# The convolution's reach over a tile's beginning moved from GpSimd to VectorE

**Profiler page.** One profiled execution on the slowest core, in us unless ns is written; L12 is line 12 of the kernel. 1 busy time (PEld: TensorE's weight loads), 2 busy tenths in 40 slices (PEclk: granted clock), 3 DMA queues, 4 the chain that ended last, 5 costly groups with the idle time before them and its releaser, 6 DMA issues.

```text
span 994.0 us, 20335 instructions; the slowest of 8 cores (990.4 to 994.0 us)
## 1 busy us (share of the span) xinstructions
PE 948.3 (95%) x4592; PEld 440.2 (44%) x4684; DVE 814.0 (82%) x1172; ACT 708.6 (71%) x1203; POOL 511.5 (51%) x773
## 2 busy tenths in 40 slices
PE   6999898989999999999999999999999999999996
PEld 3444343434444444444444444444444444444442
DVE  3588788878789888988888978988879988887856
ACT  5687768776577767877777777767777776777643
POOL 4356666654365563524554755565555455334542
PEclk9999999999999999999999999999999999999998
DMA  9979999966569657666766748667565664655344
GB/s 229 210 149 167 204 221 202 253 189 165 155 171 261 165 160 205 186 171 173 198 173 153 216 146 218 162 179 189 150 196 163 168 152 135 157 169 162 124 128 135
DMA packets 144887, 176.66 MB, mean 178 GB/s; under 512 B 79361, under 2 KB 83969, under 8 KB 144770
## 3 DMA queue, kind: packets, MB, share of 16 engines
q1 hardware_dynamic: 136706, 160.67, 58.0%
q0 software_dynamic: 8064, 14.68, 10.5%
HBM read 143.50 MB, written 29.12 MB: 174 GB/s over the span
## 4 chain that ended last, share of the span: by engine, by line
PE 69%; DVE 10%; issue 8%; ACT 7%; DMA 3%; POOL 1%; SPq 1%; DVEq 0%; ACTq 0%; POOLq 0%
PE psum L649 43%; PE psum L704 10%; PE psum L714 10%; PE psum L724 3%; DVE wk L950 2%; DMA wr<-w_in 1%; ACT wk L809 1%; DMA xs<-xp 1%; DVE ub L925 1%; ACT L809 1%; DVE wk L1033 1%; PE psum L679 1%; PE psum L691 1%; ACT L817 1%; PE psum L681 1%
## 5 line engine op out<-in xcount | busy, mean ns | idle before, releaser
L649 PE MATMUL psum<-ut,wr 128*128 128x512 bf16 x2755 | 633.8, 380 | 16.4 <-DMA wr<-w_in 4.4
L649 PEld LDWEIGHTS psum<-ut,wr 128*128 128x128 bf16 x2816 | 272.7, 98 | 340.2 <-issue 23.1
L950 DVE SCALAR_TENSOR_TENSOR wk<-psum,cvec,wk 128x511 f32<-128x511 f32 (+2 forms) x192 | 143.6, 748 | 21.3 <-ACT convh L770 2.2
L714 PE MATMUL psum<-wpg,u2t 128*128 128x512 bf16 x519 | 118.5, 379 | 0.5
L704 PE MATMUL psum<-wout,mg 128*128 128x512 bf16 x498 | 114.7, 379 | 4.5 <-POOL mg L1224 3.6
L1241 POOL TENSOR_TENSOR xrt<-xrt 128x1024 f32<-128x1024 f32 x29 | 65.1, 2245 | 97.9 <-DVE xrt L1062 97.9
L1190 POOL TENSOR_TENSOR mg<-wk 128x512 bf16<-128x512 f32 x64 | 94.8, 1481 | 10.9 <-PE psum L704 10.7
L1224 POOL TENSOR_TENSOR mg<-mg,wk 128x512 bf16<-128x512 bf16 x64 | 76.9, 1201 | 43.6 <-DVE wk L1040 42.7
L842 ACT ACTIVATE wk<-psum 128x512 f32<-128x512 f32 x64 | 38.1, 595 | 69.6 <-PE psum L649 58.1
L764 ACT ACTIVATE wk<-psum,cvec 128x512 f32<-128x512 f32 x64 | 49.8, 778 | 45.2 <-PE psum L649 25.0
L714 PEld LDWEIGHTS psum<-wpg,u2t 128*128 128x128 bf16 x528 | 51.5, 98 | 61.3
(11 more groups left out here) (160 smaller groups left out, 1484.5 us busy)
## 6 DMA issues: line engine op xcount, KB each, us to landing
wr<-win_bf SPq DMA_DIRECT2D x264, 256.0 KB, 3.4
xrt<-xp SPq DMA_DIRECT2D x32, 512.0 KB, 4.6
xs<-xp SPq DMA_DIRECT2D x30, 512.0 KB, 5.4
yp<-xrt SPq DMA_DIRECT2D x28, 512.0 KB, 3.3
wr<-w_in POOLq DMA_DIRECT2D x44, 256.0 KB, 8.4
win_bf<-wr SPq DMA_DIRECT2D x44, 256.0 KB, 7.6
xrt<-w_ple_gate SPq DMA_DIRECT2D x8, 512.0 KB, 8.2
p<-pp SPq DMA_DIRECT2D x32, 128.0 KB, 4.2
```

The costliest lines, as they stand in the source:

```text
L649: mm = pe.matmul(b[:, 0:N], lhsT=wv[:, kc, :], rhs=ut_v[:, kc, :], start=(kc == 0), stop=(kc == 7))
L714: mm = pe.matmul(b, lhsT=u2t_v[:, kc, :], rhs=wpg_v[:, kc, hf * 512:(hf + 1) * 512], start=(kc == 0), stop=(kc == 7))
L950: dve.scalar_tensor_tensor(out=acc[:, j:N], in0=bank("xl", it)[:, 0:N - j], scalar=w, in1=acc[:, j:N], op0=ALU.mult, op1=ALU.add).then_inc ...
```

**Timings so far.**

| what | value |
|---|---|
| median of 3 runs | 996.19 us (995.94 to 996.75) |
| profiled execution: time, span of the slowest core | 995.65 us, 994.0 us |
| TensorE matmuls busy | 948.3 us, 95% |
| VectorE busy | 814.0 us, 82% |
| ScalarE busy | 708.6 us, 71% |
| GpSimd busy | 511.5 us, 51% |
| chain that ended last | TensorE 69%, VectorE 10%, issue 8%, ScalarE 7% |
| TensorE waits for the merge product (GpSimd L1224) | 3.6 us in 2 waits: 1.6 at 100 to 300 us, 1.9 after 900 us |

**Computes.**

```python
proj = rmsnorm(x) @ w_in                 # xl | gl | xp | gp | ml | mp
z = concatenate([state, xl], axis=time)  # state: the 3 frames before xl
xc = sum(z[:, k:k + T] * w[k] for k in range(4)) + b
h = rg_lru(xc)                           # gates from two matmuls on xc, then a scan over time
merged = sigmoid(ml) * h * silu(gl) + sigmoid(mp) * pool_branch(xp) * silu(gp)
x = x + merged @ w_out
x = x + sigmoid(rmsnorm(x) @ w_pg) * (p @ w_ple)
y = rmsnorm(x)
```

**Patch.** The step "save" is left only for the sample tile. CONVH has two buffers per block, used in turn by odd and even tiles, and ScalarE's copy into one waits for VectorE's convolution of the tile before. VectorE now takes three small multiply-adds from the kept frames (1, 2 and 3 columns), each ahead of the long one with the same weight. HW, HC and the zeroing of HW go. Some places in the tables, and the counts of idle warming matmuls in WARM, are altered.

```diff
-           (... tgl=0.1463 ...)        # ODD, with save 1.1518, out 2.9391, smp 1.0074, atr -0.0235
+           (... tgl=0.0549 ...)        # ODD, with save 1.3158, out 2.9318, smp 0.8238, atr -0.0912
...
-WARM = dict(atr=[0, 0, 8, 11, 3, 3, 2, 2], ... pg=[0, 0, 0, 0, 1, 0, ...
+WARM = dict(atr=[0, 0, 8, 11, 3, 3, 5, 2], ... pg=[0, 0, 0, 0, 1, 2, ...
...
-    CONVH = [sb("convh%d" % c, [128, 3]) for c in range(8)]
+    CONVH = [[sb("convh%d_%d" % (c, i), [128, 3]) for i in range(2)] for c in range(8)]
...
                 if S != SAMPLE and not lasts(S):
-                    if not firsts(S):
-                        act.wait_ge(s["save"], R("save", S - 1, c))
-                    act.activation(out=CONVH[c], in_=b[:, N - 3:N], func=AF.Copy).then_inc(s["tail"], 1)
+                    if S >= 2:
+                        act.wait_ge(s["conv"], convs(S - 1, c))
+                    act.activation(out=CONVH[c][(S + 1) % 2], in_=b[:, N - 3:N], func=AF.Copy).then_inc(s["tail"], 1)
...
-                elif not firsts(S):
-                    dve.wait_ge(s["save"], R("save", S - 1, c))
-                    dve.tensor_tensor(out=acc[:, 0:3], in0=acc[:, 0:3], in1=HC[c], op=ALU.add).then_inc(s["conv"], 1)
-                    n += 1
                 for j in (1, 2, 3):
                     w = CV[:, CW + (3 - j) * 8 + c:CW + (3 - j) * 8 + c + 1]
-                    if j > 1 or S != SAMPLE and not firsts(S):
+                    if j > 1:
                         dve.wait_ge(s["conv"], n)
...
+                        if not firsts(S):
+
+                            dve.scalar_tensor_tensor(out=acc[:, 0:j], in0=CONVH[c][S % 2][:, 3 - j:3], scalar=w,
+                                                     in1=acc[:, 0:j], op0=ALU.mult, op1=ALU.add).then_inc(s["conv"], 1)
+                            n += 1
                         dve.scalar_tensor_tensor(out=acc[:, j:N], in0=bank("xl", it)[:, 0:N - j], scalar=w,
                                                  in1=acc[:, j:N], op0=ALU.mult, op1=ALU.add).then_inc(s["conv"], 1)
...
-            elif step == "save":
-
-                S, c = it
-                h, hc = CONVH[c], HC[c]
-                pool.wait_ge(s["tail"], tails[S, c])
-                pool.wait_ge(s["conv"], convs(S, c))
...
-                pool.tensor_tensor(out=HW[:, 0:3], in0=h, in1=w[:, 0:1].broadcast_to([128, 3]),
-                                   op=ALU.mult).then_inc(s["hc"], 1)
-                pool.tensor_tensor(out=HW[:, 3:5], in0=h[:, 1:3], in1=w[:, 1:2].broadcast_to([128, 2]),
-                                   op=ALU.mult).then_inc(s["hc"], 1)
-                pool.tensor_tensor(out=HW[:, 6:7], in0=h[:, 2:3], in1=w[:, 2:3], op=ALU.mult).then_inc(s["hc"], 1)
-                pool.wait_ge(s["hc"], 4 * hcs[S, c] + 3)
-                pool.tensor_tensor(out=hc, in0=HW[:, 0:3], in1=HW[:, 3:6], op=ALU.add).then_inc(s["hc"], 1)
-                pool.wait_ge(s["hc"], 4 * hcs[S, c] + 4)
-                pool.tensor_tensor(out=hc, in0=hc, in1=HW[:, 6:9], op=ALU.add).then_inc(s["save"], 1)
```

More of the change, by code:

```diff
@@ L29 @@
             tml=0.4572, sml=0.4998, gates=1.2168, tri=1.2821, exp=2.321, ti=1.7292, sqrt=2.5586, scan=2.7157,
-            out=2.6218, xphalo=0.8224, xp=0.3685, xpcopy=1.0225, win=0.9716, pl=2.009, gp=0.4619, mp=0.6519,
+            out=2.6218, xphalo=0.8224, xp=0.3685, xpcopy=1.0225, win=0.9716, pl=2.2292, gp=0.4619, mp=0.6519,
             tgp=0.6991, pg=0.7361, tmp=0.7486, smp=0.9896, spg=1.0399, add=1.0259, atr=0.2844, asq=-3.6239,
             asc=-0.1453, a2=2.3304, xcb=0.2057)
-ODD = dict(halo=-0.1214, xl=-0.0066, copy=0.0356, save=1.1518, gl=0.0033, conv=0.2148, ml=0.2853, tgl=0.1463,
+ODD = dict(halo=-0.1214, xl=-0.0066, copy=0.0356, save=1.3158, gl=0.0033, conv=0.2148, ml=0.2853, tgl=0.0549,
@@ L34 @@
            tml=0.3345, sml=0.6459, gates=1.0469, tri=1.1435, exp=1.3756, ti=1.3871, sqrt=1.6583, scan=2.4459,
-           out=2.9391, xphalo=0.5758, xp=0.8226, xpcopy=0.9192, win=1.2352, pl=1.4276, gp=0.0674, mp=0.8491,
-           tgp=0.8161, pg=1.0488, tmp=0.8496, smp=1.0074, spg=1.0572, add=1.3506, atr=-0.0235, asq=-3.5054,
+           out=2.9318, xphalo=0.5758, xp=0.8226, xpcopy=0.9192, win=1.2352, pl=1.4276, gp=0.0674, mp=0.8491,
+           tgp=0.8161, pg=1.0488, tmp=0.8496, smp=0.8238, spg=1.0572, add=1.3506, atr=-0.0912, asq=-3.5054,
@@ L37 @@
            asc=-0.8538, a2=1.3767, xcb=0.2748)
 EVEN_FIRST = dict(halo=-0.5618, xl=0.0018, copy=0.0729, save=0.1737, gl=-0.0639, conv=0.0665, ml=0.2076,
-                  tgl=0.2685, tml=0.4572, sml=0.6005, gates=1.2052, tri=1.2655, exp=2.321, ti=1.7721, sqrt=2.6735,
+                  tgl=0.2685, tml=0.4572, sml=0.6005, gates=1.2052, tri=1.3912, exp=2.321, ti=1.7721, sqrt=2.6735,
                   scan=2.6966, out=3.0058, xphalo=0.7124, xp=0.6704, xpcopy=0.7862, win=1.4173, pl=1.6557,
-                  gp=0.2277, mp=0.7044, tgp=0.6991, pg=0.8302, tmp=0.7486, smp=0.7608, spg=1.0036, add=1.4504,
+                  gp=0.2277, mp=0.7044, tgp=0.6991, pg=0.8302, tmp=0.7486, smp=0.7608, spg=1.0036, add=1.3019,
@@ L43 @@
                   atr=1.1192, asq=-3.6563, asc=0.3171, a2=2.3535, xcb=0.424)
-ODD_FIRST = dict(halo=-0.2436, xl=0.0674, copy=0.2415, save=1.508, gl=0.0998, conv=0.2148, ml=0.1911, tgl=0.1658,
+ODD_FIRST = dict(halo=-0.2436, xl=0.0674, copy=0.2415, save=1.508, gl=0.1166, conv=0.2148, ml=0.1911, tgl=0.1658,
                  tml=0.2851, sml=0.7939, gates=1.0654, tri=1.2667, exp=1.3411, ti=1.4098, sqrt=1.586, scan=2.2619,
                  out=2.7063, xphalo=0.9016, xp=0.7232, xpcopy=0.8331, win=1.2352, pl=1.6402, gp=0.2045, mp=0.8184,
-                 tgp=0.7931, pg=0.2006, tmp=0.8496, smp=0.9729, spg=1.0432, add=1.1251, atr=-0.0003, asq=-3.2427,
+                 tgp=0.7931, pg=0.2006, tmp=0.8496, smp=0.9729, spg=1.0432, add=1.1251, atr=0.0501, asq=-3.2427,
@@ L48 @@
                  asc=-1.2278, a2=1.3422, xcb=0.6036)
-OUT = dict(pb=0.6792, o=0.5879, cadd=0.6414, cast=0.8853, csq=1.065, cpow=1.7403, t=1.1566, pgm=2.3824, th=2.4169,
+OUT = dict(pb=0.6792, o=0.5879, cadd=0.6414, cast=0.8853, csq=1.065, cpow=1.9265, t=1.093, pgm=2.3824, th=2.4169,
            f=2.3834, gate=2.53, res=2.5499, ysq=2.9622, ypow=3.1639, fin=3.5446, store=3.8106)
@@ L115 @@
 C_PLACE = [(0, 17.0088, 0.5), (1, 17.9769, 0.705), (2, 18.6325, 0.606), (3, 19.2915, 0.572), (4, 20.3915, 0.966),
[6 rows of a table removed]
-LAST = len(C_PLACE) - 1
[L124 to L135, removed]
[6 rows of a table added]
+LAST = len(C_PLACE) - 1
+A_PLACE = [(-0.8363, -1.1, -0.9591), (-0.77, -0.95, -0.8738), (-0.62, -0.8616, -0.69), (-0.5, -0.66, -0.53),
+           (0.2957, -0.0023, 0), (0.42, 0.0634, 0.2), (0.62, -0.0672, 0.4365), (0.6476, 0.3576, 0.4908), (12.004,
+           11.4685, 11.9401), (13.4883, 11.4298, 12.4623), (13.9688, 12.5572, 13.8385), (15.1116, 13.5713,
+           14.1232)]
+WARM = dict(atr=[0, 0, 8, 11, 3, 3, 5, 2], xl=[3, 6], gates=[0, 0, 0, 0, 0, 0, 4, 0, 0, 0, 0, 0, 0, 0, 0, 0],
+            pg=[0, 0, 0, 0, 1, 2, 0, 0, 0, 0, 0, 0, 0, 1, 0, 0], o=[0, 0, 0, 0, 0, 0, 0, 0, 0])
+X_PLACE = [(-1.0023,), (-0.735,), (-0.7642,), (-0.7538,)]
+W_PLACE = [(-1.3776,), (-0.9908,), (-1.3309,), (-0.607,)]
 def host(S, c, per=2):
@@ L155, in plan @@
             for step, eng in L_STEPS:
-                if S == SAMPLE or step != "halo" and (step != "save" or not lasts(S)):
+                if S == SAMPLE or step not in ("halo", "save"):
                     at(t + F[step] + late, eng, step, (S, c))
@@ L382, in build_program @@
     WKTS = sb("wks", [128, 12 * 128])
-    HW = sb("hw", [128, 9])
-    HC = [sb("hc%d" % c, [128, 3]) for c in range(8)]
     XPW = sb("xpw", [128, 16 + 527])
@@ L456, in build_program @@
              "eps asq apow asc atr acp "
-             "hwz halo xl copy acc0 tail hc save gl conv ml tgl tml sml xcb gates tri exp ti a2 sqrt mul scan hst out "
+             "halo xl copy acc0 tail save gl conv ml tgl tml sml xcb gates tri exp ti a2 sqrt mul scan hst out "
              "xphalo xp xpcopy win psave pl gp mp tgp pg tmp smp spg add "
@@ L537, in build_program @@
     tails = {it: i + 1 for i, it in enumerate(it for st, it in order["act"] if st == "copy" and it[0] != SAMPLE)}
-    hcs = {it: i for i, it in enumerate(it for st, it in order["pool"] if st == "save" and it[0] != SAMPLE)}
     n_prompt_copy = {c: rank["copy", (SAMPLE, c)] - c - 1 for c in range(8)}
@@ L901, in build_program @@
         if step == "conv":
-            n += 3 if it[0] == SAMPLE or firsts(it[0]) else 4
+            n += 3 if it[0] == SAMPLE or firsts(it[0]) else 6
             n_conv[it] = n
@@ L930, in dve_program @@
                 acc = acc_of(it)
-                n = convs(S, c) - (3 if S == SAMPLE or firsts(S) else 4)
+                n = convs(S, c) - (3 if S == SAMPLE or firsts(S) else 6)
                 if S == SAMPLE:
@@ L1123, in pool_program @@
         pool.memset(P32[0][0:1, 0:128], 1.0).then_inc(s["ones"], 1)
-        pool.memset(HW, 0.0).then_inc(s["hwz"], 1)
```

(2 more changed lines are left out.)

**Predicted.** The prediction took TensorE to bound the kernel, with time to win or lose only in the opening 300 us and the tail. Savings of 3.5 and about 1 us, less 2.5, left about 2 us: 994.0 us, range 990.5 to 998.0.

**Effect.** Run time went up by 0.99%.

The changed kernel is slower. The ratio to the kernel before is 1.0099 (95% interval 1.0086 to 1.0112), about 10 us: 1006.5 us (median of four runs, 1005.59 to 1007.07) against 996.27.

A forecast was written before the change was run, and what follows sets the result against it.

The forecast's parts named there:

- the shifted places: Altered places in the tables that order each engine's instructions; taken as neutral, together with five more warming matmuls.
- a step at 154 ns: VectorE's small multiply-adds, priced at the old addition's median: 48 x 2 x 0.154, about 15 us more, less some gaps.
- the term sized at 2.5 us: Opening: the second tile's eight blocks carry the new VectorE work before the middle, costing 2.5 us at most.
- TensorE bounds the middle: Middle: TensorE, busy 99.42 of 100 us between 500 and 600 us, sets the time.
- the small steps vanish there: Saturated middle: VectorE's added work and the gaps between its dependent steps both vanish, costing nothing.
- The strongest way to the other side: Opening: small steps stall and, with shifted places, delay gate matmuls, giving 999.5 us; slower by over 0.2% had chance 0.25.
- The gain that the forecast counted on: Opening and tail: earlier merge products (3.5 us) and shorter VectorE waits (about 1), less 2.5, save about 2 us.

**Why the prediction was wrong.**

Forecast was 994.0 us, a small gain; measured was 1006.5 us against 996.27. Two causes make up the loss, both of them for the most part in the opening, where the first two tiles run interleaved. Both were shown by undoing them, the first alone and the second on top of that, in kernels whose transposing transfers were plain copies (996.8 us before the change, 1007.3 us after it, with plain copies).

**Main cause, first part: the new places reorder two input loads.** The prediction set "the shifted places" to zero without reading them. One of them, in the list X_PLACE, orders the loads of the 128-row groups of input; row groups 4 to 7 belong to the second tile. The new place lets SyncE issue the load of row group 7 ahead of that of row group 5. Group 7's load has to wait for ScalarE's fourth sum of squares until 17.5 us, and group 5's waits behind it in the same queue; ScalarE then stands 5.48 us, with the first convolution behind that wait, and TensorE 6.59 us. With only this place put back the kernel took 1000.8 us and not 1007.3: 6.5 us. I had looked at what the diff computes; a list of places is code too, since sorting it is what makes each engine's order.

**Main cause, second part: the three small VectorE steps are held by GpSimd.** The prediction priced a step at 154 ns, the median of the old addition, and so 15 us in all and 2.5 us for the opening. A small multiply-add measures 223 ns at the median, 387 ns in the mean (55.8 us / 144) and 1629 ns at most; together they take 37.9 us more than the old additions (17.9 us). Of the 144 steps 53 are held: each starts while a GpSimd instruction is running, and 48 end 13 to 29 ns after the end of one that computes. With the load order put back and the small steps reading three columns from PSUM in place of the kept frames in SBUF, none took over 222 ns, and the kernel fell from 1000.8 to 993.2 us. With them left out for the second tile alone, the only one that has them in the opening, it took 993.4 us, 7.4 us less; 5.6 of that lies between the warming matmuls ahead of the second tile's projections and the first output matmul. So the term sized at 2.5 us is 5.6 to 7.4 us. In the changed kernel that stretch grew by only 3.8 us net; what hid the rest, the relief of GpSimd or other new places, was not told apart. The old addition was held just as long when it was hit (2012 ns at most, as the rows read for the prediction say; 14 of 48 took over 0.3 us, each ending 18 to 25 ns after a GpSimd instruction), but once per block; the new form offers three chances, and puts them between the long steps in VectorE's order.

The Trainium skill, "SBUF — State Buffer", section "SBUF: two separate sides", says that a VectorE operation with two SBUF inputs and a GpSimd operation that reads SBUF exclude each other for a whole instruction. The trace agrees for GpSimd's products and sums: a step of two columns stood 1.04 us and ended with GpSimd's sum, and the long steps, with one operand from PSUM, took at most 0.75 us beside such instructions. It does not agree throughout. Eleven small steps started inside one of GpSimd's inverse roots of one column (128x1, line 1120), which read SBUF too, and took 0.20 to 0.27 us. The Trainium skill limits the rule there to GpSimd operations that read SBUF; five held steps here, one of them 1.19 us long, ran beside nothing on GpSimd but issues of weight loads.

**What was right.** TensorE bounds the middle, and 18 us more of VectorE work over the kernel (814.0 to 832.4 us busy) leave no mark there in the whole change: 746.4 us from first to last output matmul before, 745.9 after. That the small steps vanish there is not right, though. With the convolution alone changed and all places as before, the middle was 2.8 us longer (748.4 against 745.6 us), and with the new places it fell from 745.1 to 743.3 us once the small steps read PSUM and were not held. The strongest way to the other side was named rightly, small steps that stall and hold up gate matmuls in the opening, and priced at 3.2 us and 999.5 us; the steps came at 5.6 to 7.4 us, and the load order beside them. The gain that the forecast counted on, about 2 us from a freer GpSimd, is not shown alone: with the load order back and the small steps not held, 993.2 us stands against 996.8 for the kernel before with plain copies. By the ratios to the kernel before, measured beside each, that is 0.9958 against 0.9982, about 2.4 us, with intervals that overlap (0.9940 to 0.9975, 0.9971 to 0.9992), and it holds the other new places too.

**What stays open.** With the convolution alone changed the middle lost 2.8 us that the changed kernel does not lose. So the new places seem to pay that back; which of them does was not tried. No kernel had the new places with the old sums on GpSimd. Why a weight load's issue goes with a held step is open: of eight small steps that started inside one in the changed kernel five were held, and of twelve that read PSUM none.

**What to carry to other kernels.**

Moving work off a half-idle engine can lose time if what replaces it can be blocked by that engine: before adding tiny VectorE steps that have both inputs in SBUF next to a busy GpSimd, read the most and the mean of such a step in the trace, not its median, and see whether one operand can come from PSUM. (Here the kernel that read PSUM leaves the kept frames out; a form with the right frames there was not tried.) In a kernel whose queues are sorted from a table of places, a change of a place is a change of program order: list which instructions pass each other, and look for a load that waits and has come to stand ahead of one that could go.

**What was not expected of the hardware.**

Three steps of one to three columns cost as much as the hold, not as their size: 201 to 222 ns with one operand in PSUM, 202 to 1629 ns with both in SBUF. Steps are held beside GpSimd's issues of weight loads too: one of 1.19 us from 161.79 us in the changed kernel ends at 162.98 us, shortly before the end of an issue (163.05), with no compute instruction of GpSimd at that time. In the second tile such holds are 4.1 of 7.5 us.
